# Raw fp32 weights for half of the mixing stage's own-row units, and a larger ring of raw slots

### What is the reference?

```python
x = x + 0.5 * swiglu(rmsnorm(x), ffn1)
h = rmsnorm(x)
q, k, v, r, lr, sq, sk, sv, gA, gB = split(h @ w_in)
oA = rmsnorm(gated_linear_attention(q, k, v, lr)) * silu(r)   # 4 heads, recurrent state
oB = sliding_window_attention(sq, sk, sv)                     # 16 heads, window 128, sinks
m = sigmoid(gA) * (oA @ w_branch_gla) + sigmoid(gB) * (oB @ w_branch_swa)
x = x + m @ w_out
x = x + 0.5 * swiglu(rmsnorm(x), ffn2)                        # hidden width 2816
y = rmsnorm(x)
```

### What was edited?

Parts 1 and 3 of every own-row block of the mixing stage (`SQ`, `GQ`, `GR`, `GA`, `GB`: 9 blocks of 4 units, so 18 units) become native, each with an fp32 operand `hO32` that is filled beside `hO`. `hO` no longer holds high and low parts of the features that only native units use. The low parts of the split own-row units ahead of the output stages, which alternated between GpSimd and VectorE, are all made on GpSimd. The ring grows to 8, 11, 13 and 15 slots instead of 6, 9 and 11: the first growth has 4 slots, in a region that now includes keys, values and queries of the attention, and a fourth growth of 2 slots waits for the last output step of the linear attention (`OX`).

```diff
--- before.py
+++ after.py
@@ -186,7 +186,7 @@
 
 
 STEPS, N_UNITS = program_order()
-NATIVE_PARTS = {"BS": (1, 3), "BG": (1, 3), "WO": (1, 3), "F2I": (3,)}
+NATIVE_PARTS = {"SQ": (1, 3), "GQ": (1, 3), "GR": (1, 3), "GA": (1, 3), "GB": (1, 3), "BS": (1, 3), "BG": (1, 3), "WO": (1, 3), "F2I": (3,)}
 NATIVE = {units[0] for kind, name, units, b in STEPS if kind in NATIVE_PARTS and name[1] in NATIVE_PARTS[kind]}
 SPLIT_RANK = [sum(v not in NATIVE for v in range(u + 1)) for u in range(N_UNITS)]
 PARTED = {kind for kind, name, units, b in STEPS if kind not in ("F1I",) and isinstance(name, tuple)}
@@ -228,7 +228,7 @@
 
 
 BANK, BEFORE = bank_order()
-RAW, RAW_GROWN = 4, (2, 3, 2)
+RAW, RAW_GROWN = 4, (4, 3, 2, 2)
 WPARTS, WPARTS_LATE = 4, 2
 AHEAD, AHEAD_LATE, AHEAD_DVE = 3, 5, 3
 
@@ -254,8 +254,8 @@
 
 
 
-U_GROW = UNITS_OF["GB", 1][2], UNITS_OF["GA", 0][2], UNITS_OF["BG", 0][0]
-FREED_BY = (("AV", NSTEP - 1), ("LV", GH - 1), ("PS", GH - 1))
+U_GROW = UNITS_OF["GB", 1][2], UNITS_OF["GA", 0][2], UNITS_OF["BG", 0][0], UNITS_OF["BG", 0][2]
+FREED_BY = (("AV", NSTEP - 1), ("LV", GH - 1), ("PS", GH - 1), ("OX", GH - 1))
 U_LATE = UNITS_OF["BS", 0][0]
 RAW_SLOT = slots({0: RAW, **dict(zip(U_GROW, RAW_GROWN))})
 PART_SLOT = slots({0: WPARTS, U_LATE: WPARTS_LATE}, NATIVE)
@@ -263,8 +263,7 @@
 
 def low_on_pool(u):
 
-    full = u < U_MIX or (u < U_F2I and "." not in MIX_UNITS[u - U_MIX])
-    return full or (u < U_LATE and u % 2 == 0)
+    return u < U_LATE or (u < U_F2I and "." not in MIX_UNITS[u - U_MIX])
 
 
 LOW_RANK = [sum(low_on_pool(v) == low_on_pool(u) and v not in NATIVE for v in range(u + 1)) for u in range(N_UNITS)]
@@ -344,6 +343,7 @@
         HID, HIDSIZE = whole.at, 2 * KF * T * 4
         hidH = whole.place("hidH", [P, KF, T], F32R)
         hidL = whole.place("hidL", [P, KF, T], F32R)
+        hO32 = whole.place("hO32", [P, KD // 2, NO])
 
 
 
@@ -365,13 +365,13 @@
         vw = r.place("vw", [P, NWIN])
         GUP = r.at
         gup = r.place("gup", [GRANK, GH * GDK])
+        LATE2 = r.at
         kst_o = r.place("kst_o", [P, SKV, KEYS_O])
         kst_s = r.place("kst_s", [P, SKV, KEYS_S])
         vkeys = r.place("vkeys", [P, 3, P])
         cvc = r.place("cvc", [P, P])
         qo = r.place("qo", [P, SG, OWN])
         qs = r.place("qs", [P, SG, NS])
-        LATE2 = r.at
         smax = r.place("smax", [P, 2, SKV * KEYS_O])
         probs = r.place("probs", [P, 2, SKV, KEYS_O])
         pts = r.place("pts", [P, 2, SKV, 2, P])
@@ -408,6 +408,8 @@
         raw += [instead(X + s * UC * 4, f"raw{RAW + RAW_GROWN[0] + s}", [P, UC]) for s in range(RAW_GROWN[1])]
         mB = Region(X + RAW_GROWN[1] * UC * 4, D * 4).place("mB", [NO, D])
         raw += [instead(LATE1 + s * UC * 4, f"raw{len(raw) + s}", [P, UC]) for s in range(RAW_GROWN[2])]
+        raw += [instead(HID2 + KF * 2 * NO * 4 + s * UC * 4, f"raw{len(raw) + s}", [P, UC])
+                for s in range(RAW_GROWN[3])]
 
 
         r = Region(H, HSIZE)
@@ -558,7 +560,7 @@
 
 
                     grown = [i for i in range(len(RAW_GROWN)) if s >= RAW + sum(RAW_GROWN[:i])][-1]
-                    sp.wait_ge(*emptied(*FREED_BY[grown]))
+                    sp.wait_ge(*emptied(*FREED_BY[grown], 2 if FREED_BY[grown][0] in TWO_BLOCKS else 1))
                 sp.dma_start(raw[s][:, 0:n], src).then_inc(s_raw[s], 16)
 
             sp.dma_start(vec[:, :], vectors).then_inc(s_vec, 16)
@@ -578,7 +580,7 @@
         def _(pool):
 
             for u in range(N_UNITS):
-                if low_on_pool(u):
+                if low_on_pool(u) and u not in NATIVE:
                     n = unit_cols(u)
                     high, low = parts(u)
                     pool.wait_ge(s_wH, SPLIT_RANK[u])
@@ -712,10 +714,12 @@
                         "WO": (mHL, m32, emptied("MT", half)),
                         "F2I": (hO, osum, (s_xt, half + 1)),
                         "F2O": (hid2, None, emptied("HT", part)),
-                    }.get(kind, (hO, None, (s_hO, 1)))
+                    }.get(kind, (hO, hO32, (s_hO, 1)))
                     if kind in ("BG", "WO"):
                         k0 = part // 2 * KT_UNIT
                     if units[0] in NATIVE:
+                        if kind not in ("BS", "F2I"):
+                            k0 = part // 2 * KT_UNIT
                         native_part(b, units[0], last, x32, k0, ready)
                     else:
                         own_part(b, units[0], part, last, x, k0, ready)
@@ -1125,7 +1129,13 @@
                         link(normed(slice(OWN, NO), slice(S0, W0)))
                         link(dve.tensor_tensor(osum[:, :, :], osum[:, :, :], vec[:, G_MIX:G_MIX + KD].unsqueeze(2)
                                                .broadcast_to([P, KD, NO]), ALU.mult))
-                        all_parts(hO, s_hO)
+                        for q in range(NB):
+                            k = slice(2 * q * KT_UNIT, (2 * q + 1) * KT_UNIT)
+                            k32 = slice((2 * q + 1) * KT_UNIT, (2 * q + 2) * KT_UNIT)
+                            link(copy(hO[:, k, 0], osum[:, k]))
+                            dve.tensor_tensor(hO[:, k, 1], osum[:, k], hO[:, k, 0].bitcast(F32), ALU.subtract)
+                            m = dve.tensor_copy(hO32[:, q * KT_UNIT:(q + 1) * KT_UNIT], osum[:, k32])
+                        m.then_inc(s_hO, 1)
 
                         dve.memset(qebo[:, :, OWN:NO], 0.0)
                         dve.memset(qebs[:, :, 0:OWN], 0.0)
```

### What did one profiled run look like?

The page is one execution under the profiler, slowest core; times in us unless marked ns, Lnnn a source line. Parts: engine busy times, 40 slices in busy tenths (PEclk is TensorE's granted clock), DMA queues, the critical chain, the costliest instruction groups (busy, mean ns, idle before and its releaser), DMA issues.

```text
span 744.8 us, 8050 instructions; the slowest of 8 cores (737.4 to 744.8 us)
## 1 busy us (share of the span) xinstructions
PE 703.3 (94%) x3013; PEld 522.5 (70%) x3013; DVE 439.0 (59%) x636; ACT 260.1 (35%) x323; POOL 258.0 (35%) x109
## 2 busy tenths in 40 slices
PE   3899999999999999999999889879999999899995
PEld 2688888888888888888887556657777645566563
DVE  5786645645645531111129579888854586687895
ACT  2622122122122131221222455333424343755664
POOL 2365444444444443444434555515434000000000
PEclk9999999999999999999999999979999999999998
DMA  8343332332332333233333634423547299999992
GB/s 252 122 142 114 97 100 86 96 101 87 90 103 87 91 89 98 86 94 92 105 110 83 204 113 145 147 76 114 186 144 264 70 320 320 339 315 340 330 328 80
DMA packets 33078, 114.69 MB, mean 154 GB/s; under 512 B 4352, under 2 KB 4960, under 8 KB 33040
## 3 DMA queue, kind: packets, MB, share of 16 engines
q1 hardware_dynamic: 31040, 111.05, 47.5%
q10 hardware_dynamic: 2000, 3.13, 1.3%
HBM read 112.56 MB, written 1.70 MB: 153 GB/s over the span
## 4 chain that ended last, share of the span: by engine, by line
PE 68%; DVE 15%; DMA 9%; issue 3%; ACT 3%; POOL 1%; SPq 0%; DVEq 0%; ACTq 0%
PE bank L591 67%; DMA raw<-f 8%; DVE wL L1039 2%; DVE gb L1254 1%; DVE small L1305 1%; ACT wH L884 1%; DVE hL L1046 1%; DMA xT<-x 1%; DVE sqsum L1052 1%; DVE kdec L1260 1%; POOL wL L585 1%; DVE hH L1045 1%; DVE small L1295 0%; PE bank L657 0%; DVE gv L1275 0%
## 5 line engine op out<-in xcount | busy, mean ns | idle before, releaser
L585 POOL TENSOR_TENSOR wL<-raw,wH 128x1024 fp32r<-128x1024 f32 (+1 forms) x105 | 257.8, 2460 | 314.4 <-ACT wH L884 314.4
L884 ACT ACTIVATE wH<-raw 128x1024 fp32r<-128x1024 f32 (+1 forms) x186 | 192.3, 1046 | 251.3 <-PE bank L591 187.2
L591 PE MATMUL bank<-hH,wH 128*128 128x512 f32 (+1 forms) x472 | 189.2, 401 | 13.8 <-DVE hL L1046 12.3
L591 PE MATMUL bank<-hL,wH 128*128 128x512 f32 (+1 forms) x472 | 187.1, 396 | 0.0
L591 PE MATMUL bank<-hH,wL 128*128 128x512 f32 (+1 forms) x472 | 182.8, 392 | 0.0
L1039 DVE TENSOR_TENSOR wL<-raw,wH 128x1024 fp32r<-128x1024 f32 x81 | 101.0, 1270 | 30.8 <-ACT wH L884 29.5
L591 PEld LDWEIGHTS bank<-hH,wH 128*128 128x128 f32 x472 | 90.3, 191 | 37.4 <-DVE hL L1046 13.0
L591 PEld LDWEIGHTS bank<-hL,wH 128*128 128x128 f32 x472 | 90.2, 191 | 21.3 <-issue 0.5
L591 PEld LDWEIGHTS bank<-hH,wL 128*128 128x128 f32 x472 | 88.9, 188 | 21.1
L591 PE MATMUL bank<-wH,hO 128*96 128x512 f32 x276 | 95.0, 426 | 2.0 <-DVE hO L1192 1.0
L1154 DVE TENSOR_TENSOR fp<-bank,rstd 128x512 f32<-128x512 f32 x22 | 15.2, 691 | 93.5 <-PE bank L591 93.4
(11 more groups left out here) (234 smaller groups left out, 644.1 us busy)
## 6 DMA issues: line engine op xcount, KB each, us to landing
raw<-mix SPq DMA_DIRECT2D x75, 512.0 KB, 4.7
raw<-f SPq DMA_DIRECT2D x66, 512.0 KB, 12.6
raw<-f1i SPq DMA_DIRECT2D x44, 512.0 KB, 3.5
raw<-f1o SPq DMA_DIRECT2D x16, 448.0 KB, 3.3
raw<-f1o SPq DMA_DIRECT2D x8, 512.0 KB, 3.5
xT<-x SPq DMA_DIRECT2D x4, 512.0 KB, 10.2
tab<-table ACTq DMA_DIRECT2D x1, 626.5 KB, 9.6
state_s<-state ACTq DMA_DIRECT2D x1, 512.0 KB, 12.3
```

The lines of the kernel that those rows point to most:

```text
L585: pool.tensor_tensor(low[:, 0:n], raw[RAW_SLOT[u][0]][:, 0:n], high[:, 0:n].bitcast(F32), ALU.subtract).then_inc(s_low_pool, 1)
L591: return pe.matmul(out, lhsT, rhs, start=start, stop=stop, skip_group_check=True)
L884: act.activation(wH[s][:, 0:n], raw[RAW_SLOT[u][0]][:, 0:n], ACT.Copy).then_inc(s_wH, 1)
```

### What were the times without the change?

| what | value |
|---|---|
| time, median of 3 runs | 747.42 us (746.48 to 747.54) |
| the profiled execution's own time; span of its slowest core (core 1) | 746.58 us; 744.8 us |
| spans of the 8 cores | 737.4 to 744.8 us |
| granted TensorE clock, mean per core | 0.985 to 0.994 |
| busy: TensorE, VectorE, ScalarE, GpSimd | 703.3 (94%), 439.0 (59%), 260.1 (35%), 258.0 us (35%) |
| `wL` subtraction on GpSimd (L585), mean of one | 2460 ns, x105 |
| `wL` subtraction on VectorE (L1039), mean of one | 1270 ns, x81 |
| `wH` copy on ScalarE (L884), mean of one | 1046 ns, x186 |
| chain that ended last, from 540 us on | TensorE L591 42.1%, DMA raw<-f 30.6%, VectorE L1039 6.8% |

### What did the forecast say?

TensorE, nearly full and waiting mostly for VectorE, was taken to bound the mixing stage, and the full weight stream the time from 600 us. Native units +7, waits -5, clock -2, ring -3 gave -3 us: 744.5 us, range 737 to 752 us.

### Did it help?

Faster: a run takes 1.5% less time than it did.

The changed kernel takes 735.24 us (median of 4 runs, 734.33 to 736.03), against 746.95 us for the kernel before beside it: ratio 0.9852, 95% interval 0.9838 to 0.9865, so 11 us faster (11.7 us between the medians). The forecast was 744.5 us.

The account below looks back on a forecast made before the run.

Parts of the forecast that it names:

- The price on TensorE: Mixing stage: 18 native units at 1.80 us instead of 1.40 us add 7 us, all on TensorE's path.
- What VectorE's relief gives back: Mixing stage: VectorE loses about 16 subtractions of 1.27 us, which takes back 5 us of TensorE's 8.8 us of waits.
- The clock: Mixing stage: 2 us taken back of the roughly 5 us that the lower granted clock (0.87) costs.
- The ring: Full weight stream from 600 us: two units loaded earlier, 1.05 MB at 332 GB/s, save 3.2 us.
- The way to the slower side: Mixing stage: native units keep slots longer, loads come late, waits stay; about 751 us; chance of over 0.2% slower 0.30.

### Why was the forecast on the right side and too small?

The change took the kernel from 746.95 to 735.24 us, where 744.5 us and at least 737 us were forecast.

**The main cause.** Half of the own-row units of the mixing stage (389 to about 600 us) are native: TensorE multiplies their weights as raw fp32, with no high and low part. So 18 copies leave ScalarE and 18 subtractions leave VectorE and GpSimd; with 6 others moved from VectorE to GpSimd these have 13 and 5 fewer. The steps of VectorE that TensorE waits for come earlier: TensorE's waits in that stage fell from 13.1 to 5.3 us (mean of the cores), and the granted clock between 409 and 510 us rose from 0.944 to 0.985. The native units carry nearly all of it: without the larger ring the kernel took 737.9 us, and with the other 6 low parts left on VectorE 737.1 us.

How the gain divides between the engines is shown in part. Work that computes nothing, put back on one engine at a time, cost by the ratios 4.6 us for 11 subtractions on VectorE, 2.2 us for 15 copies on ScalarE (with overlapping intervals), and 15.5 us for 15 subtractions on GpSimd, which made the kernel slower than before (751.4 us). But the change took only 5 subtractions from GpSimd. What their going is worth wasn't measured; in proportion, as an estimate, 5 us. VectorE's busy time agrees with a figure of that size: it fell by 21.4 us, of which 15.9 us are the 13 subtractions themselves and at most 5.5 us less stretching, where the 15 subtractions put back on GpSimd had stretched it by 18.6 us. To be won were 17 us, the 11 us of gain and the price of 5.9 us on TensorE, so GpSimd's 5 subtractions aren't most of it. The three figures for the engines don't add up to it; the rest isn't divided.

**How GpSimd's load reaches TensorE.** By way of VectorE: with the 15 subtractions on GpSimd, 12.8 of TensorE's 13.8 us of waits were for VectorE. While GpSimd subtracts, VectorE's copies from SBUF to SBUF and its instructions with two SBUF inputs can last until GpSimd is done (a copy of 32 columns 2.37 us in place of 0.17 us), and a product of a PSUM bank and an SBUF tile doesn't (0.69 us in either case).

The Trainium skill, SBUF — State Buffer, section "Who interferes with whom", states that GpSimd's SBUF ports are a pair that VectorE shares with it, that the pair is an exclusive lock, held by whoever issues first for the whole instruction in VectorE's two-port modes (which SBUF copies can enter), and that a VectorE instruction with two SBUF inputs contends with a GpSimd instruction that reads SBUF. This trace agrees: the copy and the instructions with two SBUF inputs were stretched, the product of a PSUM bank and an SBUF tile wasn't.

**The price on TensorE: nearly right.** Forecast were 7 us for 18 native units, from a distance of 1.80 us between two starts; the unit itself takes 1.72 us against 1.39 us for a split one, so 5.9 us.

**What VectorE's relief gives back: mis-sized.** This step failed. The forecast took VectorE to lose 16 subtractions of 1.27 us and took back 5 us of waits, out of 8.8 us that it had read in two kinds of wait. The measured fall is 7.8 us in the mean of the cores, and 9.8 us (15.0 to 5.2 us) on the core that it had read, where all the waits of that stage had been 15.0 us; and that with only 13 subtractions fewer. With the clock, below, the forecast let the mixing stage end where it did, and it ended 8.4 us earlier. The mean of 1.27 us hid that three of the subtractions between 409 and 450 us took 2.5 us, since GpSimd was subtracting too. VectorE had also stood 11.8 us before subtractions, in its fixed order, until ScalarE had copied the high part; but with the other 6 low parts left on VectorE 9.7 us of such waits were there again, and the kernel was only 0.2% slower, so this is at most a small part of what was missed. That GpSimd's load stretches VectorE's work wasn't seen at all, and with it the sign of a part of the change: moving the low parts from VectorE to GpSimd with nothing native makes the kernel 0.7% slower (752.8 us).

**The clock: 2 us forecast, about 5 us by the granted clock.** 0.041 x 101 us = 4.1 us between 409 and 510 us, and 0.008 x 90 us = 0.7 us from there to 600 us, are estimates from the granted clock (0.944 to 0.985, and 0.992 to 1.000). In the kernel before, TensorE had idled ahead of a slow stretch (busy for 1.51 of 5 us, then 5 us at 0.50 of the full clock); after the change the stretch from 470 to 510 us is at full clock. More waits don't always bring the lower clock back: with the 11 subtractions back on VectorE the waits were 3.0 us longer and the clock was 0.990. Why isn't shown.

**The ring: 3 us forecast, none shown.** The larger ring alone leaves the time as it was (ratio 0.9994, 0.9974 to 1.0014). Without it the change takes 0.9871 against 0.9852, intervals overlapping, and the six cores with an undisturbed clock have the same mean span (731.5 and 731.4 us). The step that failed is that two more slots ahead of the full stream save the transfer time of two units. Why nothing comes of it wasn't tested; TensorE was itself busy for 98.9 of the 100 us from 600 us on (mean of the cores) in the kernel before. So the forecast erred both ways, 3 us too much for the ring and 5.6 us too little for the waits and the clock, and the first hid a part of the second.

**The way to the slower side** was that native units hold their slots longer, so that ScalarE stands before units that have not landed. It does: between 405 and 510 us it waits 31.4 us for weights on core 1, where before it waited 28.9 us for TensorE. But no wait of TensorE comes of it: after the change all of its waits in the mixing stage are for VectorE.

**The slowest core.** The metric is the slowest core. Before the change the cores' spans differed (737.4 to 744.8 us), and so did TensorE's waits on them (11.1 to 15.0 us); after it the spans are 728.6 to 732.5 us. In these two executions 3.0 us of the gain are this. Over all four executions of the changed kernel the slowest core stood 1.1 to 3.1 us above the mean, over seven of the kernel before 2.9 to 5.5 us, so 2 us or so is the better figure. The forecast had nothing on it.

The account for the mean core: waits -7.8, native units +5.9, clock -4.8, which is -6.7 us of the measured -8.4 us. The other 1.7 us aren't traced.

### What carries over to other kernels?

Ask of a subtraction or copy on GpSimd what VectorE does in that time: a copy of 0.2 us on the way to TensorE took 2.4 us there, and work moved from VectorE to GpSimd cost VectorE 22.8 us of longer instructions for 18.8 us of subtractions saved. Look at the spread of durations of one form in the timeline, not at its mean: two lengths of the same instruction point to something that the mean hides. Count all the waits of the engine that limits, not the two largest kinds. When work is put back to find a cause, put back as much as was taken away: three times as much shows the way that it acts and not its share. And doing without work altogether, even at a price on the fullest engine (6 us here), can be worth more than moving it.

### What was not expected of the hardware?

VectorE's copies from SBUF to SBUF and its instructions with two SBUF inputs take their own time, or up to 2.2 us more while GpSimd subtracts (2.4 us for one of its subtractions): 0.17 or 2.37 us for a copy of 128x32, 1.22 or 2.5 us for a subtraction of 128x1024, 1.23 or 3.28 us for a scan of 128x512. A native fp32 product on 96 rows of output costs 0.86 us for 512 columns (1.72 us for two), where three fp32r products cost 0.69 us: only a quarter more.
